# The last prompt tile's expert sums from gathered V rows, and the samples in the dense sums

## The edit

The gathered tokens are now the 128 tokens of the last prompt tile, one token to a partition with its 128 picks; the other 384 prompt tokens and the 32 samples (416 columns) go through the dense sums, in parts of 256 and 160 columns. The samples get gate steps (2 batches); the last prompt tile gets none and takes its turn second. A layer has 128 gathers of rows and 128 of activations instead of 32 and 32, and 8 buffers instead of 4; they are asked for in blocks of 4. The cast of the weights' high part goes from VectorE to ScalarE. The activations are loaded in two pieces. At the end eight matmuls with the identity bring the sums to columns.

```diff
-ROUTE = (SAMPLE, 0, 1, 2, 3)
-SPAN = {SAMPLE: 2, 0: 7, 1: 7, 2: 7, 3: 7}
-PICKS = NS_ * HEADS * TOPK // P
-V_HOMES = 4
-TILE_BATCHES = {t: 0 if t == SAMPLE else P // BATCH for t in ROUTE}
+OWN_TILE = 3
+ROUTE = (SAMPLE, OWN_TILE, 0, 1, 2)
+SPAN = {SAMPLE: 4, OWN_TILE: 5, 0: 7, 1: 7, 2: 7}
+OWN = 128
+DENSE = T - OWN
+PICKS = HEADS * TOPK
+BLOCK = 4
+V_HOMES = 8
+TILE_BATCHES = {t: (NS_ if t == SAMPLE else P - OWN if t == OWN_TILE else P) // BATCH for t in ROUTE}
...
+                def load_act(lane, src):
+                    for at, to in ((0, OWN_AT), (OWN_SEG.stop, T)):
+                        n = to - at
+                        dst = 0 if at == 0 else OWN_AT
+                        sp.dma_start(AB[:, lane, :, dst:dst + n], src[:, :, at:to]).then_inc(act_in[lane], 16)
...
-                                           WT[:, grp, pw, j, h * MID:(h + 1) * MID],
+                                           WT[:, grp, pw, j, (0, MID)[h]:(MID, DENSE)[h]],
...
+                def weights_high(grp):
+                    for j in range(4):
+                        cast.n += 1
+                        act.wait_ge(wf_ready, cast.at())
+                        act.copy(WT[:, grp, 0, j, :], AB[:, grp, j, :]).then_inc(w_high, 1)
...
                     for lane in range(2):
                         act.wait_ge(v_done, turn * 2 + ((GROUPS - 1) * l + lane + 1))
                         high(lane, 1.0)
+                        weights_high(lane)
...
+                for i in range(V_HOMES // 2):
+                    gather_row(i)
                 for lane in range(2):
                     pool.wait_ge(act_stored[lane], 16 * (l + 1) * BODIES)
+                for i in range(2 * BLOCK):
+                    gather_act(i)
+                for i in range(V_HOMES // 2, V_HOMES):
+                    gather_row(i)
+                for n in range(2, PICKS // BLOCK):
+                    for i in range(BLOCK * n, BLOCK * (n + 1)):
+                        gather_act(i)
+                    for i in range(BLOCK * n, BLOCK * (n + 1)):
+                        gather_row(i)
...
+                def own_block(n):
+                    at = slice(BLOCK * n, BLOCK * (n + 1))
+                    dve.wait_ge(own_in[n % 4], 16 * BLOCK * (l * (PICKS // BLOCK // 4) + n // 4 + 1))
+                    link(dve.tensor_tensor(OWN_W[0:OWN, at], OWN_ACT[0:OWN, at], OWN_GATE[0:OWN, at], ALU.mult))
+                    for i in range(BLOCK * n, BLOCK * (n + 1)):
+                        own_sum(i)
...
-                    for j in range(4):
-                        weigh(g, j)
+                    weigh(g)
                     low(g % 2, 1.0)
-                    if g == SUMS_FROM:
-                        dve.wait_ge(own_in, 16 * PICKS * (l + 1))
-                        link(dve.tensor_tensor(OWN_W, OWN_ACT, OWN_GATE, ALU.mult))
-                    if SUMS_FROM <= g < SUMS_FROM + PICKS // SUMS_BY:
-                        for d in range(SUMS_BY):
-                            own_sum(SUMS_BY * (g - SUMS_FROM) + d)
+                    weights_low(g)
+                    while block < (g - 1) * PICKS // (BLOCK * (GROUPS - 2)):
+                        own_block(block)
+                        block += 1
```

More of the change, by code:

```diff
@@ L150, in turn_group, with dense_at @@
 def turn_group(tile):
-    return None if tile == SAMPLE else SPAN[tile] - 3
+    if TILE_BATCHES[tile] == 0:
+        return None
+    return SPAN[tile] - (3 if TILE_BATCHES[tile] == P // BATCH else 2)
 def gate_steps(tile, i, j):
-    if tile == SAMPLE:
-        return range(0)
+    if TILE_BATCHES[tile] < P // BATCH:
+        return range(j, j + 1) if TILE_BATCHES[tile] and i == SPAN[tile] - 1 else range(0)
     first = i - (SPAN[tile] - 2)
     return range(8 * first + 2 * j, 8 * first + 2 * j + 2) if first >= 0 else range(0)
+def dense_at(tile, b):
+    if tile == SAMPLE:
+        return NP_ - OWN + b * BATCH
+    return tile * P + b * BATCH
 def _u_phase():
@@ L309, in build @@
         taps_home = sb("taps", [P, 2 * P])
-        spare_home = sb("fold", [P, NS_])
+        spare_home = sb("which", [P, 1])
         def part(at, *shape, dt=F32):
@@ L353, in build @@
         YS = early[:, 0:D]
[L354 to L359, removed]
+        v_home = [home[:, i * D:(i + 1) * D] for home in (ACCF, H[:, :, :].rearrange("p k t -> p (k t)"))
+                  for i in range(V_HOMES // 2)]
+        OWN_GATE, OWN_ACT, OWN_W = part(17408, PICKS), part(17536, PICKS), part(17664, PICKS)
+        ACT_I, ROW_I = part(17792, PICKS, dt=U32), part(17920, PICKS, dt=U32)
+        WHICH = spare_home[:, 0:1]
         S = part(0, 4, NQ, NKEYS)
@@ L402, in build @@
         ahead = H[:, :, :].rearrange("p (a j) t -> p a j t", a=2)
-        AB = part(0, 2, 4, NP_)
-        GB = arena[:, 4096:4096 + 2 * NP_ * 8]
-        WT = part(12288, 2 * 4 * NP_).bitcast(F16).rearrange("p (g s j t) -> p g s j t", g=2, s=2, j=4)
+        AB = part(0, 2, 4, DENSE)
+        GB = arena[:, 4096:4096 + 2 * DENSE * 8]
+        WT = part(12288, 2 * 4 * DENSE).bitcast(F16).rearrange("p (g s j t) -> p g s j t", g=2, s=2, j=4)
+        PART_A = part(6656, PICKS)
         raw = [ring[:, i, :] for i in range(2)]
@@ L438, in build @@
         v_done = sem("v_done")
-        rows_found, own_in, sums_done, fold_made = (sem(x) for x in "rows_found own_in sums_done fold_made".split())
+        rows_found, sums_done = (sem(x) for x in "rows_found sums_done".split())
+        own_in = [sem(f"own_in{i}") for i in range(4)]
         v_in = [sem(f"v_in{i}") for i in range(V_HOMES)]
@@ L464, in ps_expert @@
         def ps_expert(i, h):
-            return PS[:, 2 * h + i // 2, 512 * (i % 2):512 * (i % 2) + 512].rearrange("p (b c) -> p b c", b=2)
+            n = (MID, DENSE - MID)[h]
+            return PS[:, 2 * h + i // 2, 512 * (i % 2):512 * (i % 2) + 2 * n].rearrange("p (b c) -> p b c", b=2)
         block = ctx.enter_context(nc.Block())
@@ L492, in _ @@
             view = gates_dram.rearrange("p g t e -> g p (t e)")
-            of_prompt = act_dram.rearrange("p m (j t) -> p m j t", j=4)
+            of_token = act_dram.rearrange("p m (j t) -> p m j t", j=4)
             for l in range(LAYERS):
@@ L557, in spill @@
                     sp.wait_ge(act_read, U_ACT[l] + GATE_AT[tile, 2 * b + 1] + 1)
[L558 removed]
+                    sp.dma_start(gates_dram[:, :, dense_at(tile, b):dense_at(tile, b) + BATCH, :],
                                  stage[:, n % 2, :, :, :]).then_inc(g_written[n % 2], 16)
@@ L593, in next_g @@
                     if isinstance(body, int):
-                        dst, src = GB[:, (body % 2) * NP_ * 8:(body % 2 + 1) * NP_ * 8], view[body + 2][:, 0:NP_ * 8]
+                        dst, src = GB[:, (body % 2) * DENSE * 8:(body % 2 + 1) * DENSE * 8], view[body + 2][:, 0:DENSE * 8]
                     else:
-                        dst = GB[:, bass.ds((body % 2) * (NP_ * 8), NP_ * 8)]
-                        src = view[bass.ds(body + 2, 1)].rearrange("o p n -> (o p) n")[:, 0:NP_ * 8]
+                        dst = GB[:, bass.ds((body % 2) * (DENSE * 8), DENSE * 8)]
+                        src = view[bass.ds(body + 2, 1)].rearrange("o p n -> (o p) n")[:, 0:DENSE * 8]
                     sp.dma_start(dst, src).then_inc(g_in, 16)
@@ L606, in v_turn @@
                         sp.wait_ge(w_ready, body * 8 + (l * NKEYS + 4 * lane + 4 + 2))
-                        src = of_prompt[:, group, :, 0:NP_] if isinstance(group, int) else \
-                            of_prompt[:, bass.ds(group, 1), :, :].rearrange("p o j t -> p (o j) t")[:, :, 0:NP_]
-                        sp.dma_start(AB[:, lane, :, :], src).then_inc(act_in[lane], 16)
+                        load_act(lane, of_token[:, group, :, :] if isinstance(group, int) else
+                                 of_token[:, bass.ds(group, 1), :, :].rearrange("p o j t -> p (o j) t"))
                 with sp.Fori(0, BODIES - 2) as body:
@@ L808, in sample_scores, with own_to_columns @@
                 mm.then_inc(mm_done, 1)
-            def fold_samples(l):
+            def own_to_columns(l):
                 u = begin("dve")
-                pe.wait_ge(fold_made, 1)
                 pe.wait_ge(sums_done, PICKS * (l + 1))
                 for k in range(KD):
-                    mm = pe.matmul(ps(u)[:, k * NS_:(k + 1) * NS_], YS[:, k * P:(k + 1) * P], FOLD, start=True, stop=True)
+                    mm = pe.matmul(ps(u, D)[:, k * P:k * P + OWN], YS[0:OWN, k * P:(k + 1) * P], ident[0:OWN, 0:OWN],
+                                   start=True, stop=True)
                 mm.then_inc(mm_done, 1)
@@ L827, in u_block, with turn_picks @@
                 mm.then_inc(mm_done, 1)
-            def turn_picks(n):
+            def turn_picks(n, sample):
                 u = begin("act")
@@ L833, in turn_picks @@
                 pe.wait_ge(gates_ready, n)
-                for j in range(2):
-                    pe.transpose(ps(u)[:, j * P:(j + 1) * P], KEYS[:, j, :], ident[:, :])
```

(125 more changed lines are left out.)

11 lines of the change are left out of this document (5 added, 6 removed).

## The program it belongs to

```python
def peer(h, wq, k1, k2, u, v):
    ...
    def block_fn(hb):                                   # 128 tokens
        ...
        sc, sel = lax.top_k(cand, PEER_TOPK)
        eidx = jnp.take_along_axis(cidx, sel, axis=-1)  # 8 heads x 16 experts a token
        g = jax.nn.softmax(sc, axis=-1)
        act = jax.nn.gelu(jnp.einsum('phkd,pd->phk', u[eidx], hb))
        return jnp.einsum('phk,phkd->pd', g * act, v[eidx])
```

## Where the time went without the edit

| | before |
|---|---|
| time, median of 3 | 3559.99 us (3558.86 to 3561.13) |
| profiled execution | 3560.65 us, span 3558.8 us |
| granted TensorE clock, mean | 0.995 |
| busy: TensorE, VectorE, ScalarE, GpSimd | 99%, 65%, 28%, 5% |
| chain that ended last, by engine | TensorE 93%, VectorE 3%, DMA 3%, ScalarE 1% |
| largest lines of that chain | L856 (V phase) 38%, L825 (U phase) 38% |
| DMA | 688.30 MB, mean 193 GB/s |

### Its profile

How to read it: one execution, slowest core, us unless ns; L and a number is a source line. 1 busy time by engine, 2 the same in 40 slices (tenths; PEclk the granted TensorE clock), 3 DMA queues, 4 the chain that set the end, 5 groups by cost and what they waited for, 6 DMA issues and landing times.

```text
span 3558.8 us, 70400 instructions
## 1 busy us (share of the span) xinstructions
PE 3516.8 (99%) x31732; PEld 3017.9 (85%) x31732; DVE 2307.2 (65%) x3627; ACT 1009.6 (28%) x922; POOL 186.7 (5%) x160
## 2 busy tenths in 40 slices
PE   8999999999999999999999999999999999999998
PEld 5588888888888888888878888888888888888887
DVE  5979756555554677776555895556565466777765
ACT  4243333333342211121232433433333411111111
POOL 0000000000004101100000000000000050111000
PEclk9999999999999999999999999999999999999999
DMA  9921345555458556665323223646463775666541
GB/s 375 367 109 72 146 170 182 195 186 182 169 192 334 202 224 236 257 248 202 128 86 107 97 85 146 201 163 217 155 204 145 261 284 206 236 252 259 208 189 61
DMA packets 228719, 688.30 MB, mean 193 GB/s; under 512 B 14992, under 2 KB 152352, under 8 KB 193440
## 3 DMA queue, kind: packets, MB, share of 16 engines
q1 hardware_dynamic: 211824, 651.09, 49.1%
q0 software_dynamic: 11296, 33.60, 2.4%
q10 hardware_dynamic: 5392, 0.56, 0.1%
HBM read 539.92 MB, written 145.30 MB: 193 GB/s over the span
## 4 chain that ended last, share of the span: by engine, by line
PE 93%; DVE 3%; DMA 3%; ACT 1%; issue 0%; SPq 0%; DVEq 0%; ACTq 0%
PE PS L856 38%; PE PS L825 38%; PE PS L664 5%; PE PS L844 3%; PE PS L782 3%; PE PS L652 2%; PE PS L755 1%; PE PS L714 1%; DMA arena<-gates_dram 1%; DMA ring<-whole_w 1%; DVE ring L1488 1%; DMA arena<-act_dram 1%; PE PS L694 1%; PE PS L740 0%; ACT ring L1064 0%; PE PS L795 0%
## 5 line engine op out<-in xcount | busy, mean ns | idle before, releaser
L825 PE MATMUL PS<-X,ring 128*128 128x256 f16 (+1 forms) x12288 | 1435.3, 279 | 2.4 <-ACT arena L1260 2.4
L825 PEld LDWEIGHTS PS<-X,ring 128*128 128x128 f16 x12288 | 1199.4, 98 | 221.4 <-issue 2.8
L856 PE MATMUL PS<-arena,ring 128*128 128x256 f16 x12288 | 1345.4, 273 | 6.5 <-DVE ring L1488 6.5
L856 PEld LDWEIGHTS PS<-arena,ring 128*128 128x128 f16 x12288 | 1204.0, 98 | 147.7 <-issue 7.1
L1488 DVE SCALAR_TENSOR_TENSOR ring<-ring 128x4096 f16<-128x4096 f32 x148 | 654.5, 4423 | 540.0 <-ACT ring L1064 540.0
L1064 ACT ACTIVATE ring<-ring 128x4096 f16<-128x4096 f32 x148 | 535.1, 3616 | 1103.7 <-PE PS L856 1064.7
L1946 DVE TENSOR_TENSOR arena<-arena 128x512 f32<-128x512 f32 x256 | 279.4, 1092 | 438.1 <-PE PS L856 387.6
L1288 ACT ACTIVATE H<-PS 128x544 f32<-128x544 f32 x256 | 159.9, 625 | 979.0 <-PE PS L825 979.0
L1401 POOL DMA_INDIRECT ACC<-V,taps x64 | 89.7, 1402 | 2827.6 <-DMA gates_dram<-ACC 2143.2
L1950 DVE TENSOR_TENSOR arena<-arena 128x512 f16<-128x512 f32 x256 | 177.3, 693 | 8.8
L782 PE MATMUL PS<-X,ring 128*128 128x256 f16 (+1 forms) x1152 | 140.7, 283 | 4.0 <-DVE ring L1488 4.0
(11 more groups left out here) (205 smaller groups left out, 1853.7 us busy)
## 6 DMA issues: line engine op xcount, KB each, us to landing
ring<-U SPq DMA_DIRECT2D x64, 2048.0 KB, 10.6
ring<-V SPq DMA_DIRECT2D x64, 2048.0 KB, 7.9
act_dram<-H SPq DMA_DIRECT2D x64, 1088.0 KB, 5.0
gates_dram<-ACC SPq DMA_DIRECT2D x64, 1024.0 KB, 5.5
arena<-gates_dram SPq DMA_DIRECT2D x32, 2048.0 KB, 16.3
arena<-act_dram SPq DMA_DIRECT2D x64, 1024.0 KB, 12.1
ring<-split_w SPq DMA_DIRECT2D x17, 2048.0 KB, 8.6
arena<-whole_w SPq DMA_DIRECT2D x11, 2048.0 KB, 12.0
```

Of the source, the lines that this page charges most:

```text
L825: mm = pe.matmul(ps_row(u)[:, COLS[half]], parts[lane][:, pu, k * 512 + j * P:k * 512 + (j + 1) * P], h16(k, half, ph), start=(k == n == 0 ...
L856: mm = pe.matmul(ps_expert(i, h)[:, c % 2, :], parts[lane][:, pv, j * D + c * P:j * D + (c + 1) * P], WT[:, grp, pw, j, h * MID:(h + 1) * ...
```

## Expected

The prediction took TensorE to bound both halves of a layer. From 3560 us it took 235 for narrower matmuls and 24 for gate steps and added 17 given back: 3318 us, range 3285 to 3400.

## Timing with the edit

New time over old: 0.9286, so faster.

The kernel after takes 3304.86 us (median of 4, 3299.75 to 3306.08) against 3559.43 us before (median of 4): a ratio of 0.9286, 95% interval 0.9269 to 0.9302. That is 255 us less, and 13 us under the 3318 forecast, within the range of 3285 to 3400.

The account below looks back on a forecast made before the run.

Parts of the forecast that it names:

- TensorE sets the pace of the V phase: In the expert sums TensorE is busy 672 of 674 us, while VectorE and the transfers have room.
- A 160-column matmul takes 71 ns: V phase: half the matmuls shrink from 256 to 160 columns; a group falls from 21.0 to 17.3 us, saving about 235 us.
- Six batches of gate steps fewer a layer give 24 us: Gate steps fall from 32 batches to 26 a layer: 384 matmuls at 62.4 ns, 24 us saved.
- VectorE needs 15.7 us a group: V phase: VectorE's splits, gate products, low weights and row sums take 15.7 us a group, under TensorE's 17.3.
- The transfers reach a share of 0.9 at 350 GB/s: V phase: 6.0 MB a group in 17.3 us; gathers asked two blocks ahead hide a landing of 8.1 us.
- The way to the other side: Gathers land one at a time, 35 us a group instead of 21, about 4430 us; chance of slower 0.04.
- 17 us are given back: 17 us set against the saving for the longer tail, groups with two blocks of sums and crowded transfers.
- The casts go to ScalarE and are counted as gone: VectorE's 15.7 us a group in the V phase counts no casts, as they have gone to ScalarE.

## Looking back

### Why the prediction was right, and the step that missed

The main cause is the narrower matmul. With the second half of the expert sums cut from 256 to 160 columns and nothing else changed (the last 96 prompt tokens get no sums there), the kernel before fell from 3560.44 to 3314.28 us, by 246 us; with that half made 256 columns wide again, the kernel after took 3544.48 us. The whole change brought 255 us.

- **TensorE sets the pace of the V phase (the expert sums), before and after.** It held: TensorE was busy for 400.0 of 400 us in a steady stretch after the change.
- **A 160-column matmul takes 71 ns, a group of 512 experts (192 matmuls) 17.3 us, 235 us saved.** It measured 69.5 ns, 192 x 89.5 = 17.2 us a group and 245.9 us. The mechanism is right, and 10.9 of the 13 us between forecast and measurement lie in this term. The forecast lay between a line through the 62.4 ns of a 128-column matmul in the gate steps (74 ns) and a price in proportion to columns (68 ns); the truth was near the latter. The Trainium skill, in "TensorE: Matmul & The Clock Gate", section "Back-to-back issue gap", has a gap for an isolated matmul at the full clock of N / 2.4 + 2.5 ns, by which an estimate is 69.2 ns for 160 columns and 109.2 for 256: the traces agree, 69.5 and 109.5. The same section has about 81 ns for a sustained stream of weight loads and matmuls of 128 columns; the gate steps' 62.4 ns here differ, and the measurement decides.
- **Six batches of gate steps fewer a layer give 24 us.** They gave 23.3.
- **VectorE needs 15.7 us a group and stays under TensorE.** It was busy for 356.5 of 400 us, which is 15.3 us of 17.2. Even the four casts put back on it, 388 of 400 us, made no wait in the steady groups.
- **The transfers reach a share of 0.9 at 350 GB/s, and asking two blocks ahead hides the landings.** They reached 0.92 at 348 GB/s, and the gathers of rows landed in a median of 8.1 us. With all gathers and sums left out the kernel took 3299.17 us against 3304.86, with intervals that overlap. The way to the other side, gathers that land one at a time, did not happen: 96 gathers of rows were issued in 400 us of a steady stretch, one per 4.2 us, half of one landing time. (The price put on that way, about 4430 us, charged all 64 groups; sums stand in 60 of them, and by the same working it is about 4350.)
- **17 us are given back by a longer tail, groups with two blocks of sums and crowded transfers.** This is the step that missed. No row of the trace before stood behind the 17 us, and that its size came out near is luck. In the profiled executions the two TensorE savings make 269.2 us and the spans differ by 260.8, so 8.4 us were given back: TensorE's idle time grew by 11.3 us and its other work shrank by 2.9. The medians differ by 254.6 us, so by them it is 14.6; the execution profiled after is the shortest of its four, and where the remaining 6.2 us lie no trace shows. The places were wrong. With all gathers and sums left out the time did not change beyond the noise, so groups with two blocks and crowded transfers cost nothing that was measured, and from the last matmul of the sums to the end of the program it is 13.5 us against 12.9. The idle time grew at three other places, and two of them follow from the change: the start of the two V phases, 10.7 us of waits against 6.5, and the turn between the layers, 7.8 us against 3.6. At the turn the last 72 matmuls of the sums, which cover VectorE's normalisation, take 5.14 us instead of 8.02. The third, 2.5 us at 31 us of the program, comes before any of the changed work, and this wait varies between 3.9 and 6.8 us from kernel to kernel.
- **The casts go to ScalarE and are counted as gone.** This belongs to the same miss. The relief bought no time, since VectorE had room; but ScalarE works through its program in order, and at the start of a V phase the casts stand behind the last gelus and a 3.6 us split, so that TensorE waited 5.4 us for the first weights; before its last gelu ScalarE sat idle for 4.9 us with the product to be cast already there. With the casts back on VectorE the kernel took 3291.93 us, and this wait fell from 10.7 to 1.4 us for both layers. The Trainium skill, in "TensorE: Matmul & The Clock Gate", section "Architectural detail: the array is 16× 32×32, not 1× 128×128", calls ScalarE's and VectorE's queues strict FIFO; the timeline agrees, the product being ready at 1091.3 us and its cast starting at 1103.6.
- GpSimd was not priced at all. It was busy for 88 of the 674 us of layer 0's V phase before and for 330 of 400 us of a steady stretch after, close enough to the limit that it should have had a line in the forecast. That it cost no time is shown by the run without gathers, not by the forecast.

That the moved cast costs the time at the start of the V phase is shown by the run that moved it back, but other places in ScalarE's program for the first casts were not tried. The wait between the layers was no run's own question; its parts can be read from two of them: 6.3 us with the narrower half alone in the kernel before, 5.0 us with the half wide again in the kernel after, 7.8 us with both changes and 3.6 us with neither. So the narrower filler adds about 2.7 us, and the rest of the change about 1.4. The timelines have a reason for the latter that no run tested: VectorE puts the gathered tokens' sums back in eight steps that take 2.16 us together, where two steps for the samples took 0.85 us before.

### What to carry to other kernels

Where one engine is busy all the time, price the change by that engine's work alone, and use the other engines only to ask whether any of them passes it; here 256 gathers a layer and the sums over their rows cost nothing that was measured, because every other engine stayed under the 17.2 us that TensorE needs for a group. Moving an operation to an idle engine can cost time if that engine's program has it stand behind slower work at the start or end of a phase, where there is no slack to hide it; here that was 5.4 us of TensorE in each layer. What narrower work uncovers is to be looked for where its old length covered another engine's chain, as at the turn between the layers.

### What was not expected of the hardware

In the trace after, 57 of the 59 gathers that GpSimd began while VectorE was splitting V rows ended only after that split. At first sight it looks like a matter of the kind of gather: one of 128 single activations of 4 bytes held GpSimd longer on average than one of 128 rows of 4 KB. The costliest groups after:

```profile
L1445 POOL DMA_INDIRECT ACC<-V,arena x128 | 179.8, 1405 | 2167.8 <-DMA gates_dram<-ACC 2113.7
L1450 POOL DMA_INDIRECT arena<-act_dram,arena x256 | 503.4, 1966 | 150.4 <-issue 77.4
```

The shortest of either is about 0.94 us, but the activation gathers reach 10.3 us. The timeline after shows what runs beside a long one:

```profile
1367.31 4.42 DVE L1541 SCALAR_TENSOR_TENSOR ring<-ring 128x4096 f16<-128x4096 f32 x1 [0.26 <-ACT ring L1096]
1368.18 4.37 POOL L1450 DMA_INDIRECT arena<-act_dram,arena  x1 [0.30 <-issue]
```

The gather ends 0.82 us after VectorE's split of V rows, the 4.42 us operation beside it, does. In this trace all 66 gathers over 2.5 us, of 512, overlap such a split. With the cast back on VectorE 62 gathers began during a split, and each ended 0.81 to 0.95 us after it. That points to the moment and not to the size of what is fetched: in this order it is mostly the activation gathers that meet the splits, and 49 of the 66 are theirs. With the second half of the matmuls wide again only 8 gathers began during a split, and the same 256 activation gathers took 1104 ns on average instead of 1966. The load of the DMA engines does not account for it: with the cast back on VectorE their share is 0.92 as after, and the activation gathers took 1676 ns and at most 4.4 us; with the wide half it is 0.77, and one still took 10.3 us. That VectorE holds these gathers is read from the traces; no run left the splits out.
